# Partial sums of the first tiles' v and gates as the modulation weights land, and a new place for the sample's state casts and additions

## The edit

The first chunks of w_ada are laid out by quarters of the features (256 of the scale beside the same 256 of the shift), so that `mod` q, `modpost` q and `bT` q go quarter by quarter. `vg` is loaded in two halves, one ahead of `ada` 2, one ahead of `ada` 3. `bgz` and `v` 0 to 3 accumulate by quarters (`vpart` 0 to 3) into five banks held open. For the sample, `sg_cast` moves from the end of tile 8's round to tile 9's round behind `H`; `kve` 4 and 5 move ahead of `og`, `kve` 7 and 6 ahead of `yc`, and `kvs` 6 takes bank 0 in place of bank 5.

```diff
 pe_order:
-    for j in (1, 2, 3):
-        yield "mod", j
-    yield "bgz", 0
-    yield "v", 0
+    yield "mod", 1
+    yield "vpart", 0
+    yield "mod", 2
+    yield "vpart", 1
+    yield "mod", 3
+    yield "vpart", 2
+    yield "vpart", 3
     yield "bgu", 0
     yield "bgu", 1
-    for j in (1, 2, 3):
-        yield "v", j
...
+def vparts(q):
+    return {0: [(-1, (0,)), (0, (0,)), (1, (0,)), (2, (0,))],
+            1: [(-1, (1,)), (0, (1,)), (1, (1,)), (2, (1,)), (3, (0, 1))]}.get(q, [(j, (q,)) for j in range(-1, NB)])
...
         elif what == "kvs":
-            use((what, i), (5, 1)[i % 2])
+            use((what, i), 0 if i == 6 else (5, 1)[i % 2])
...
+                elif what == "vpart":
+                    pe.wait_ge(in_vg[i // 2], 16)
+                    emptied(("bT", i))
+                    for j, quarters in vparts(i):
+                        key = ("bgz", 0) if j < 0 else ("v", j)
+                        b = take(key) if 0 in quarters else U[key][0]
+                        for q in quarters:
+                            for kc in (2 * q, 2 * q + 1):
+                                if j < 0:
+                                    m = pe.matmul(pb[b][0:16, :], lhsT=w_vg[:, kc, 512:528], rhs=hTb[:, kc, :], start=(kc == 0), stop=(kc == 7))
+                                else:
+                                    m = pe.matmul(pb[b][:, :], lhsT=h_dst(j, kc), rhs=w_vg[:, kc, 0:512], start=(kc == 0), stop=(kc == 7))
+                        if i == 3:
+                            m.then_inc(full[b], 1)
...
 act_order, tile k:
                 yield "H", k
+                if k == SPOS:
+                    yield "sg_cast", 0
...
-                if k == SPOS - 1:
-                    yield "sg_cast", 0
                 if k + 2 <= NT:
                     yield "sq", k + 2
...
 ScalarE and VectorE, step bT:
-                    act.wait_ge(modpost, 2)
-                    emptied(("mod", 2))
-                    emptied(("mod", 3))
+                    act.wait_ge(modpost, 2 * i + 2)
+                    emptied(("mod", i))
...
 dve_order:
-            for j in range(2):
-                yield "modc", j
-            yield "modpost", 0
-            for j in (2, 3):
-                yield "modc", j
-            yield "bT", 0
-            yield "bT", 2
+            for q in range(4):
+                yield "modc", q
+                yield "modpost", q
+                if q % 2 == 0:
+                    yield "bT", q
...
                 yield "T", (k + 1 if k < LAST else NT + 1)
+                if k == SPOS + 1:
+                    yield "kve", 4
+                    yield "kve", 5
                 if k != NB:
                     yield "og", k - 1
                 yield "r", k
                 if k == SPOS + 1:
-                    yield "kve", 4
-                    yield "kve", 5
+                    yield "kve", 7
+                    yield "kve", 6
                 yield "yc", k
                 if end is not None:
                     yield "out", end
-                if k == SPOS + 1:
-                    yield "kve", 6
-                    yield "kve", 7
...
 pool_order:
             yield "ada", 1
+            yield "vg", 0
             yield "ada", 2
...
+                elif what == "vg":
+                    pool.dma_start(out=wmix[:, 0:2112], in_=w_vgd[:, 0:2112]).then_inc(in_vg[0], 16)
                 elif what == "w_in":
+                    pool.dma_start(out=wmix[:, 2112:4224], in_=w_vgd[:, 2112:4224]).then_inc(in_vg[1], 16)
                     load_ada(3)
-                    pool.dma_start(out=wmix[:, 0:4224], in_=w_vgd).then_inc(in_vg, 16)
```

More of the change, by code:

```diff
@@ L265, in bank_uses @@
     for what, i in pe_order():
-        if what in ("bgz", "bgu", "bqk", "bH", "bC", "bB") or (what in ("v", "r") and i < NB) or (what == "mod" and i in (4, 5)):
+        if what == "vpart":
+            for j, quarters in vparts(i):
+                if 0 in quarters:
+                    use(("bgz", 0) if j < 0 else ("v", j), (2, 3, 1, 4, 5)[j + 1])
+        elif what == "bgu":
+            use((what, i), 6 + i)
+        elif what in ("bqk", "bH", "bC", "bB") or (what == "r" and i < NB) or (what == "mod" and i in (4, 5)):
             use((what, i), FIRST[ring_first[0] % 5])
@@ L269, in bank_uses @@
         elif what == "mod" and i < 4:
-            use(("mod", i), (0, 2, 3, 0)[i])
+            use(("mod", i), 0)
         elif what == "bT":
@@ L442, in build_program @@
         in_ada = [sem(f"in_ada{i}") for i in range(3)]
-        in_vg, in_H, in_C, in_r, in_B, in_qk = [sem(f"in_w_{n}") for n in ("vg", "H", "C", "r", "B", "qk")]
+        in_vg = [sem(f"in_w_vg{i}") for i in range(2)]
+        in_H, in_C, in_r, in_B, in_qk = [sem(f"in_w_{n}") for n in ("H", "C", "r", "B", "qk")]
         in_wo = sem("in_w_out")
@@ L579, in tensor_program @@
                     pe.wait_ge(in_ada[ADA_SLOT[i]], 16 * ADA_USE[i])
-                    if i // 2 in VEC_SLOT:
+                    if i < 4 or i // 2 in VEC_SLOT:
                         for h in range(4):
@@ L613, in tensor_program @@
                     b = take(("gz", i))
-                    pe.wait_ge(in_vg, 16)
+                    pe.wait_ge(in_vg[1], 16)
                     if i == SPOS:
@@ L1167, in dve_order @@
                     yield "out", end
-                if k == SPOS + 1:
-                    yield "kve", 6
-                    yield "kve", 7
                 if k == 7:
-                    yield "modpost", 1
+                    yield "modpost", 4
             yield "qk", LAST
@@ L1223, in vector_program @@
                     b = U["mod", i][0]
-                    if i // 2 in VEC_SLOT:
+                    if i < 4:
+                        for v in range(2):
+                            d = dve.tensor_tensor(out=modT[:, v, 2 * i:2 * i + 2, :],
+                                                  in0=pb[b][:, 64 * v:64 * v + 64].rearrange("p (k s) -> p k s", k=2)[:, :, 0:17],
+                                                  in1=V(cst_f[:, C_BA + 8 * v + 2 * i:C_BA + 8 * v + 2 * i + 1], [[1, 2], [0, 17]]), op=ALU.add)
+                        d.then_inc(free[b], 1)
+                    elif i // 2 in VEC_SLOT:
                         dve.tensor_tensor(out=modT[:, VEC_SLOT[i // 2], 4 * (i % 2):4 * (i % 2) + 4, :],
@@ L1232, in vector_program @@
                 elif what == "modpost":
-                    slot, last = (0, 1) if i == 0 else (2, 7)
-                    emptied(("mod", last - 1))
+                    slot, kcs, last = (0, slice(2 * i, 2 * i + 2), i) if i < 4 else (2, slice(0, 8), 7)
+                    n = kcs.stop - kcs.start
+                    c0 = C_NG + slot * 4 + kcs.start
                     emptied(("mod", last))
-                    dve.tensor_scalar(out=modT[:, slot, :, :], in0=modT[:, slot, :, :], scalar1=1.0, scalar2=None,
+                    if i == 4:
+                        emptied(("mod", last - 1))
+                    dve.tensor_scalar(out=modT[:, slot, kcs, :], in0=modT[:, slot, kcs, :], scalar1=1.0, scalar2=None,
                                       op0=ALU.add).then_inc(modpost, 1)
                     dve.wait_ge(modpost, 2 * i + 1)
-                    dve.tensor_tensor(out=modT[:, slot, :, :], in0=modT[:, slot, :, :], in1=V(cst_f[:, C_NG + 8 * i:C_NG + 8 * i + 1], [[1, 8], [0, 17]]),
+                    dve.tensor_tensor(out=modT[:, slot, kcs, :], in0=modT[:, slot, kcs, :], in1=V(cst_f[:, c0:c0 + 1], [[1, n], [0, 17]]),
                                       op=ALU.mult).then_inc(modpost, 1)
@@ L1246, in vector_program @@
                 elif what == "T" and i >= DT:
-                    dve.wait_ge(modpost, 4)
+                    dve.wait_ge(modpost, 10)
                     for j in (8, 9):
@@ L1264, in vector_program @@
                     b = U["T", i][0]
-                    dve.wait_ge(modpost, 2 if i < NT else 4)
+                    dve.wait_ge(modpost, 8 if i < NT else 10)
                     for j in (2, 3):
@@ L1285, in vector_program @@
                     b = U["bT", i][0]
-                    dve.wait_ge(modpost, 2)
-                    emptied(("mod", 2))
-                    emptied(("mod", 3))
+                    dve.wait_ge(modpost, 2 * i + 2)
+                    emptied(("mod", i))
                     filled(("bT", i))
@@ L1830 @@
     vecs += [cols(ba)]
+    parts = [np.concatenate([wa[:, v * D + 256 * q:v * D + 256 * (q + 1)] for v in VECS[:2]], axis=1) for q in range(4)]
+    parts += [wa[:, v * D + h * 512:v * D + (h + 1) * 512] for v in VECS[2:] for h in range(2)]
     shared = {
-        "w_ada": np.stack([chunk(wa[:, v * D + h * 512:v * D + (h + 1) * 512]) for v in VECS for h in range(2)]),
+        "w_ada": np.stack([chunk(w) for w in parts]),
         "b_ada_row": ba.reshape(1, -1),
```

## What the kernel has to compute

```
mod = silu(c) @ w_ada + b_ada                    # per sequence; split into sh1, sc1, g1, sh2, sc2, g2
h = rmsnorm(x, norm1_g) * (1 + sc1) + sh1
proj = h @ w_in                                  # q, k, v, gz, r, bg, cg, hin
logd = log_sigmoid(gz @ w_gate_up + b_gate) / 16 # gates of the gated linear attention
S_t = diag(exp(logd_t)) S_{t-1} + k_t^T v_t ;  o_t = q_t S_t     # 4 heads, per token
yc = bg * conv3(cg * hin)
x = x + g1 * (concat(rmsnorm(o) * silu(r), yc) @ w_out)
h = rmsnorm(x, norm2_g) * (1 + sc2) + sh2
x = x + g2 * (square(relu(h @ w_up)) @ w_down)
y = rmsnorm(x, final_g)                          # also returned: the final S and conv states
```

## Where the time went without the edit

| | |
|---|---|
| time, median of 3 runs | 865.07 us (865.0 to 866.14) |
| the profiled execution: its own time, its span | 865.24 us, 863.7 us |
| spans of the 8 cores | 858.4 to 863.7 us |
| granted TensorE clock, mean of each core | 0.993 to 0.995 |
| busy: matmul, VectorE, ScalarE, GpSimd | 804.2, 373.5, 313.3, 237.3 us |
| chain that ended last: PE, DMA, ACT, DVE, issue | 88%, 5%, 2%, 2%, 1% |

### One profiled run, no edit

The page is one execution under the profiler, slowest core; times in us unless marked ns, Lnnn a source line. Parts: engine busy times, 40 slices in busy tenths (PEclk is TensorE's granted clock), DMA queues, the critical chain, the costliest instruction groups (busy, mean ns, idle before and its releaser), DMA issues.

```text
span 863.7 us, 18792 instructions; the slowest of 8 cores (858.4 to 863.7 us)
## 1 busy us (share of the span) xinstructions
PE 804.2 (93%) x6862; PEld 542.9 (63%) x6862; DVE 373.5 (43%) x707; ACT 313.3 (36%) x803; POOL 237.3 (27%) x265
## 2 busy tenths in 40 slices
PE   0379999998989999999999999999999999999996
PEld 0324566676767677775666666666666666666663
DVE  0214755564564556652334353342632524325232
ACT  2245454356465445633223232232322322223121
POOL 2300336665675566632020020010200202002020
PEclk9999999999999999999999999999999999999999
DMA  8999713867233785499933031030130200301001
GB/s 181 165 182 169 134 54 88 183 208 132 79 89 111 172 171 125 139 167 181 183 87 110 1 64 60 13 106 6 38 86 13 98 14 13 110 13 50 1 34 41
DMA packets 31136, 83.53 MB, mean 97 GB/s; under 512 B 16052, under 2 KB 16836, under 8 KB 26312
## 3 DMA queue, kind: packets, MB, share of 16 engines
q0 software_dynamic: 5616, 39.36, 27.0%
q1 hardware_dynamic: 25432, 42.98, 16.3%
HBM read 96.58 MB, written 20.12 MB: 135 GB/s over the span
## 4 chain that ended last, share of the span: by engine, by line
PE 88%; DMA 5%; ACT 2%; DVE 2%; issue 1%; SPq 0%; POOL 0%; POOLq 0%; DVEq 0%; ACTq 0%
PE pb L563 56%; PE pb L767 27%; DMA wmix<-w_in_vg 2%; DMA wg_sb<-w_gate_up 2%; PE pb L651 1%; PE pb L609 1%; DMA h2T<-xp 1%; PE pb L592 0%; PE pb L674 0%; ACT wpre L886 0%; DVE h2T L1281 0%; PE pb L720 0%; DVE hT L1281 0%; ACT late L1002 0%; PE pb L702 0%
## 5 line engine op out<-in xcount | busy, mean ns | idle before, releaser
L563 PE MATMUL pb<-h2T,wmix 128*128 128x256 bf16 (+3 forms) x1288 | 157.5, 280 | 7.9 <-DMA wmix<-w_in_vg 7.9
L1692 POOL TENSOR_TENSOR xr<-xr,tmpG 128x512 f32<-128x512 f32 x33 | 40.8, 1268 | 391.0 <-DVE tmpG L1440 391.0
L563 PEld LDWEIGHTS pb<-h2T,wmix 128*128 128x128 bf16 (+1 forms) x1288 | 120.6, 98 | 43.7 <-issue 10.8
L563 PE MATMUL pb<-h2T,wpre 128*128 128x256 bf16 (+1 forms) x1152 | 124.7, 267 | 0.1
L1043 ACT ACTIVATE er<-pb 128x512 f32<-128x512 f32 x68 | 40.7, 598 | 220.3 <-PE pb L563 220.3
L563 PEld LDWEIGHTS pb<-h2T,wpre 128*128 128x128 bf16 x1152 | 107.5, 98 | 18.8 <-issue 0.2
L563 PE MATMUL pb<-hT,wmix 128*128 128x128 bf16 (+1 forms) x1768 | 108.3, 220 | 2.3 <-ACT G_s L882 1.3
L563 PEld LDWEIGHTS pb<-hT,wmix 128*128 128x128 bf16 (+1 forms) x1768 | 100.9, 98 | 7.0 <-issue 4.2
L1043 ACT ACTIVATE u_p<-pb 128x512 f32<-128x512 f32 x68 | 40.6, 598 | 83.3 <-PE pb L563 83.3
L1636 POOL TENSOR_TENSOR xr<-xr,tmpG 128x512 f32<-128x512 f32 x30 | 37.8, 1265 | 71.8 <-DVE tmpG L1354 71.8
L1430 DVE SCALAR_TENSOR_TENSOR hT<-pb,er 128x512 bf16<-128x512 f32 x28 | 19.3, 689 | 85.0 <-ACT er L1043 85.0
(11 more groups left out here) (213 smaller groups left out, 1147.8 us busy)
## 6 DMA issues: line engine op xcount, KB each, us to landing
wpre<-w_ada POOLq DMA_DIRECT2D x12, 1024.0 KB, 15.7
xr<-x_spill SPq DMA_DIRECT2D x17, 512.0 KB, 4.0
x_spill<-xr SPq DMA_DIRECT2D x15, 512.0 KB, 4.1
yp<-xr SPq DMA_DIRECT2D x15, 512.0 KB, 2.7
xr<-xp SPq DMA_DIRECT2D x11, 512.0 KB, 4.7
wpre<-w_up POOLq DMA_DIRECT2D x4, 1024.0 KB, 10.1
wmix<-w_up POOLq DMA_DIRECT2D x4, 1024.0 KB, 21.9
wmix<-w_down POOLq DMA_DIRECT2D x4, 1024.0 KB, 24.0
```

The costliest lines, as they stand in the source:

```text
L563: m = pe.matmul(out, lhsT=lhsT(kc), rhs=rhs(kc), start=(kc == 0), stop=(kc == nk - 1))
L1692: pool.tensor_tensor(out=x[:, half * 512:(half + 1) * 512], in0=x[:, half * 512:(half + 1) * 512], in1=tmpG[:, half * 512:(half + 1) * 512 ...
```

## Expected

The prediction took TensorE to bound the kernel; gains of 3.0 us at the start, 4.0 in tile 9's round and 2.0 in tile 10's sum to 9.0, so 865.1 - 9.0 = 856.1 us, range 853 to 861.

## Measured

Change in run time: -1.1%.

The changed kernel takes 855.46 us (median of 4 runs) against 865.04 us in 4 runs of the kernel before. The ratio is 0.9887, with a 95% interval of 0.9868 to 0.9907: 9.6 us less, against 9.0 forecast.

What follows compares the result with a forecast made beforehand.

Steps and rivals of the forecast that it cites:

- The start: Start of the kernel: with 20 matmuls behind the last w_ada chunk, q and k projections begin 3.5 us earlier; 3.0 counted.
- What bounds the kernel: Whole kernel: TensorE, 88% of the chain that ended last; what it idles or runs slowly before steady work returns at the end.
- The casts: Tile 9's round: casts run under the output projection, ending a 2.97 us wait and slow matmuls behind it; 4.0 us counted.
- The additions: Tile 10's round: two waits for state additions, 1.40 and 0.66 us, go; with less slow restart 2.0 us counted.
- the gate chain: Start: gates, scan and exponentials begin only behind the same gate steps, no longer hidden behind v; 3.0 us counted, not 3.5.
- The sum: Whole kernel: the three gains add up to 9.0 us, taking the time from 865.1 to 856.1 us.

## Looking back

### Why the prediction was right

The time was forecast at 856.1 us and came at 855.46, from 865.04. The main cause is the sample's steps: with both of their moves on the old start the kernel took 857.0, 8.0 less than before. With the state casts alone put back the kernel took 860.3 us, 4.9 more than the changed kernel's 855.4, and with the state additions alone put back 858.8, 3.4 more. The start adds the other 1.6 us. The three add up to 9.9 us, so they are nearly independent.

- **What bounds the kernel.** The forecast said that TensorE bounds it and that idle time ahead of the steady work comes back at the end. That held: from tile 11's gates to the end the slowest core took 602.2 us before and 602.3 after, and the median core 601.9 and 602.2.
- **The casts: 4.0 forecast, 4.9 measured.** The mechanism was right: ScalarE cast for 3.88 us ahead of the transposed attention output, and TensorE waited 2.97 us. The term was too small because only part of the slow matmuls was counted. With the casts put back the wait was 2.9 to 3.2 us on seven of the cores and 2.2 on one, but the 16 matmuls behind it took 3.61 us on one core and 6.54 on the slowest, at granted clocks of 1.00 and 0.50 to 0.53. The slowest of eight cores sets the time, so the price is the wait and the worst of eight restarts; which core that is changes from run to run, and the three runs took 858.25, 860.27 and 860.61 us.
- **The additions: 2.0 forecast, 3.4 measured.** Again the slow matmuls were counted too low. The two waits (1.40 and 0.66 us, of which 0.40 is left) come to 1.7 us, and in the run with the additions put back five cores lost little more than that, 1.9 us. Three lost 3.2 to 3.5, since their next 32 matmuls took up to 3.50 us instead of 1.95.
- **The start: 3.0 forecast, 1.6 measured.** The forecast let the last load land when it had landed before, with 20 of the 40 matmuls behind it, and so put the q and k projections 3.5 us earlier; the median of the cores is 3.3, and the last load landed at 47.2 us instead of 47.4. The cause was right too: with all 40 matmuls behind the last chunk in the same order of loads, the projections began 3.9 us later than in the changed kernel and 0.6 later than before the change. It also took 0.5 us off because the gate chain no longer hides behind v; between the projections and tile 4's gates 0.7 to 0.8 us were lost, but that the gate chain is what took them is not shown. What the forecast missed is tile 4's round. The change gave the batch's later steps other PSUM banks, so that the second row of modulation gates (`g1` of the reference) needs the bank that has just been filled, and its matmuls start late. On 6 of 8 cores the 32 matmuls behind it then take 3.0 to 3.5 us instead of 1.96, on core 1 at a granted clock of 0.54. The stretch to tile 5's gates grew from 30.65 to 32.3 us; with the old banks alone put back it is 31.2, and what makes the rest is open.
- **The sum** came out well because the errors, 0.9 and 1.4 too little and 1.4 too much, largely cancel, which is luck.

The slowest core's trace by itself would have misled. Its projections began 5.1 us earlier, but it was also the core whose weights had come last, and the slowest core after the change is another one. The medians of the cores gave the size of the start.

On the slow matmuls, the Trainium skill ("TensorE: Matmul & The Clock Gate", section "What's actually happening") states that TensorE's clock has two levels, half rate after idling and full rate when busy, and that the change falls at a point that varies because the watching does not begin with the kernel. The traces agree on the two levels and on chance: with the casts put back the same wait of about 2.9 us left one core at 1.00 and another at 0.50. Idling alone does not explain the fall behind a wait of 0.22 us that is told below, nor that the same short wait left 7 of 8 cores fast in the kernel with all 40 matmuls behind the last chunk.

### What to carry to other kernels

Price a wait of the matmul engine as the wait plus the slow restart of the worst core, not of the one you happen to trace; here even two waits of 1.4 and 0.7 us close together found three cores of eight that paid. When an order change shifts a ring of buffers, check which later steps now meet in one buffer: here that took back about a third of what the start gained. An engine's order is worth a look wherever a long job without a near deadline stands ahead of a short one that the bottleneck waits for; here the 3.9 us of casts cost nothing that the traces show once they ran under the output projection: that tile's round takes 18.04 us, and the round before it 18.06.

### What the runs showed of the hardware that was not expected

A very short wait was followed by the low clock. In tile 4's round of the changed kernel TensorE was idle for only 0.22 us between two rows of float32 matmuls with 18 rows of weights, and then the granted clock of core 1 fell. These are the stretches of its busy times there:

```profile
105.00:108.00 3.00, 3.00 (x22) 1.00 0.17 36
108.00:110.00 2.00, 1.78 (x4) 1.00 0.00 0
110.00:113.50 3.50, 3.50 (x34) 0.54 0.86 309
113.50:116.00 2.50, 2.50 (x18) 0.96 0.07 20
```

TensorE is busy for the whole of the stretch in which the clock reads 0.54; what makes it fall there was not settled. With the old banks, where the four matmuls follow each other without a wait, no core slowed.

And the granted clock is not the whole story of the first matmuls: in the kernel before, the 8 matmuls behind the wait for the v weights took 0.45 us each (3.57 us) in stretches whose granted clock reads 1.00, while in the changed kernel, with v's matmuls already at 31 us, the clock of the same stretch reads 0.5 to 0.9. Core 1 ran 11 matmuls in the same 3.5 us before and after, with readings of 1.00 and 0.67:

```profile
50.00:53.50 3.50, 3.50 (x11) 1.00 0.98 164
```

```profile
50.00:53.50 3.50, 3.50 (x11) 0.67 1.01 163
```

Whether the reading of 1.00 misses the lower level there, or something else slowed those matmuls, no run decides. On that core the clock of the changed kernel reads 0.91 from 25 to 45 us and 0.72 from 45 to 57, where it read 1.00 before. That is 0.006 of the mean over the span, about as much as the difference of the core's two mean clocks, 0.989 against 0.994; so the lower mean of the faster kernel cannot be read as a loss.
